# Moving one of two weight chunks behind the turning of the probabilities in a prompt attention

## The chip, the cores and the metric
The kernel runs on 1 core of one Trainium2 chip. The metric is the device time of one execution in microseconds (us), as the median over runs.

## The reference, cut to what matters
One inference step of a decoder trunk with two layers, for a prompt of 256 tokens and for 8 samples of 8 tokens that share all weights. Of each layer the change touches two things that don't depend on each other: the differential attention of the prompt, and the conditioning (a vector times a large matrix, whose slices scale, shift and gate the activations later in the layer).

```python
mod = jax.nn.silu(c) @ ada_w[l] + ada_b[l]
sh1, sc1, g1, sh2, sc2, g2 = [m[:, None, :] for m in jnp.split(mod, 6, axis=-1)]
...
s = jnp.einsum('bqhmd,bkhmd->bhmqk', q, k).astype(jnp.float32) * (DQK_A ** -0.5)
s = s - slopes[None, :, None, None, None] * dist
s = jnp.where(dist >= 0, s, -jnp.inf)
p = jax.nn.softmax(s, axis=-1)
a = p[:, :, 0] - lam * p[:, :, 1]
return jnp.einsum('bhqk,bkhd->bqhd', a.astype(v.dtype), v)
```

## The kernel before, in words
Every engine runs a program written out by hand; the engines meet at semaphores only. The order of the work on an engine is the order of the code. TensorE (PE) runs, in each layer: the input projection, the attention of the prompt, the attention of the samples over their paged cache, the DeltaNet heads, the output projection and the channel mixer.

**The units.** The prompt attention is eight units, `units = [(h, qt) ...]` in the code of PE, 4 heads by 2 query blocks. A unit with qt = 0 (units 0, 2, 4, 6: "even") has 128 keys, one with qt = 1 ("odd") has 256. A unit passes through the engines like this:
- PE, `scores(u)` (L1062): two products of queries and keys into a pair of PSUM banks. They are issued one unit ahead: `scores(u + 1)` stands at the head of unit u.
- DVE, `p_max(u)` (L1961, L1964): distance term and row maximum. On DVE it stands as p_max(u + 1), then p_probs(u).
- ACT (L1539): the two exponentials with their sums.
- DVE, `p_probs(u)` (L1972 to L1976): the weighted difference of the two softmaxes, in `scb`; it counts `s_pA`.
- PE (L1076): waits for `s_pA`, then turns (transposes) the probabilities into PSUM bank 4, one instruction for each 128 keys; counts `s_pT`.
- ACT (L1552): copies them to `ptr`; counts `s_pTc`.
- PE (L1082): waits for that, then the product with the values into bank 5; counts `s_pV`.
- ACT (L1554): copies the result out; counts `s_pO`. On ACT the exponentials of unit u + 1 stand behind it.

**The conditioning chunks.** A chunk is 128 rows by 2048 columns of `ada_w`, 1024 KB, in one of the six places of `ring`. `ada_rows` (L967 to L973) multiplies it: four matmuls, one for each 32-column strip of the array, and each is two instructions in the trace. Sixteen chunks belong to the prompt attention of a layer, two to each unit, k = 2(u % 4) and 2(u % 4) + 1: units 0 to 3 fill bank 6, units 4 to 7 bank 7. Each counts `s_chunk`, and that frees its place: the queue of SyncE (`load`, L544) starts the next load of the ring when the chunk six before has been used. Behind the chunks of this stage stand further loads (six chunks of the next layer's conditioning in layer 0, four of the output projection in layer 1) and then eight pages of the value cache (L603).

**After a bank's eight chunks**, ACT copies it (`mod_rows`, L1469, 128x512), PE turns that (`ada_turn`, L979) and DVE adds the bias (L1861). For bank 6 this happens in unit 4, for bank 7 in unit 7 and behind it.

**Behind the attention** PE waits for the last `s_pO` and goes on to the sample attention: `turn_key` (L1099) turns a page of keys, ACT copies it (L1576), and L1117 multiplies it. The keys come in pages of 256 KB through four buffers, `kring`; GpSimd (POOL, L675) asks for page p when page p - 4 has been turned.

Of the kernel before, what the change touches and what calls it, by code (L numbers as in the profile page):

```python
# [176 lines left out]
def trunk_kernel(nc, x_p, x_s, cache_k, cache_v, st_conv, st_delta, ptab, c_p, c_s, w_in, w_out, lam_p,  # L177
# [3 lines left out]
    with ExitStack() as ctx:  # L181
# [268 lines left out]
        def full(pos, e=0):  # L450

            return s_full[pos % RING], 16 * (pos // RING + 1) + e * (16 * MLP_POS // RING)
# [4 lines left out]
        def ada_pos(l, q, k):  # L457

            if q == 0:
                return k if l == 0 else POS_NEXT + k  # L460
            return POS_ADA[l] + KT * (q - 1) + k
# [246 lines left out]
        def _(pe):  # L708
# [258 lines left out]
            def ada_rows(l, q, k, bank):  # L967
                pos = ada_pos(l, q, k)
                pe.wait_ge(*full(pos))
                for g in range(4):  # L970
                    m = mm(ps[32 * g:32 * g + 32, bank, :], siluC[:, k, :], ring[:, pos % RING, 512 * g:512 * (g + 1)],
                           start=(k == 0), stop=(k == KT - 1))
                m.then_inc(s_chunk, 1)  # L973

            def ada_turn(l, q, bank):
                pe.wait_ge(s_adE, 3 * l + q + 1)
                out = ps[:, bank, 0:144].rearrange("p (g t j) -> p g t j", g=4, t=4)
                for t in range(4):
                    m = mm(out[:, :, t, :], mrow[:, t * P:(t + 1) * P],  # L979
                           ident.rearrange("p (g j) -> p g j", g=4)[:, :, 0:9], start=True, stop=True)  # L980
                m.then_inc(s_adT, 1)
# [7 lines left out]
            for l in range(DEPTH):  # L989
# [60 lines left out]
                def scores(u):  # L1050
                    h, qt = units[u]
                    nk = P * (qt + 1)
                    if u == 0:
                        fill(8, 3)
                        pe.wait_ge(s_kst, l + 1)
                        pe.wait_ge(s_tailc, l + 1)
                        pe.wait_ge(s_l2r, 4 * (l + 1))
                    if u >= 2:
                        pe.wait_ge(s_pM, 8 * l + u - 1)
                    for m_ in range(2):  # L1060
                        r = slice(64 * m_, 64 * m_ + 64)
                        m = mm(ps[:, 2 * (u % 2) + m_, 0:nk], pA[r, h, qt * P:(qt + 1) * P],  # L1062
                               pA[r, 4 + h, 0:nk], start=True, stop=True)
                    m.then_inc(s_pS, 1)

                scores(0)
                for u, (h, qt) in enumerate(units):
                    if u + 1 < 8:
                        scores(u + 1)
                    for k in range(2 * (u % 4), 2 * (u % 4) + 2):  # L1070
                        ada_rows(l, 1 + u // 4, k, 6 + u // 4)
                    pe.wait_ge(s_pA, 8 * l + u + 1)
                    if u >= 1:
                        pe.wait_ge(s_pTc, 8 * l + u)
                    for kb in range(qt + 1):
                        m = tr(ps[:, 4, kb * P:(kb + 1) * P], scb[:, u % 2, kb * P:(kb + 1) * P], ident)  # L1076
                    m.then_inc(s_pT, 1)
                    pe.wait_ge(s_pTc, 8 * l + u + 1)
                    if u >= 1:
                        pe.wait_ge(s_pO, 8 * l + u)  # L1080
                    for kb in range(qt + 1):
                        m = mm(ps[:, 5, 0:P], va[:, kb, h * P:(h + 1) * P], ptr[:, u % 2, kb * P:(kb + 1) * P],  # L1082
                               start=(kb == 0), stop=(kb == qt))
                    m.then_inc(s_pV, 1)
                    if u % 4 == 0 and u:
                        ada_turn(l, 1, 6)
# [325 lines left out]
        def _(act):  # L1412
# [52 lines left out]
            def mod_rows(l, q, bank):  # L1465
                act.wait_ge(s_chunk, ada_pos(l, q, KT - 1) + 1)
                if l or q:
                    act.wait_ge(s_adT, 3 * l + q)
                A(mrow, ps[:, bank, :], ACT.Copy).then_inc(s_adE, 1)  # L1469
# [4 lines left out]
            for l in range(DEPTH):  # L1474
# [59 lines left out]
                for u in range(8):  # L1534
                    h, qt = u // 2, u % 2
                    nk = P * (qt + 1)
                    act.wait_ge(s_pM, 8 * l + u + 1)
                    for m_ in range(2):
                        m = A(scb[:, u % 2, 512 * m_:512 * m_ + nk], scb[:, u % 2, 512 * m_:512 * m_ + nk], ACT.Exp,  # L1539
                              bias=small[:, 100 + 4 * (u % 2) + m_:101 + 4 * (u % 2) + m_],  # L1540
                              accum_out=small[:, 102 + 4 * (u % 2) + m_:103 + 4 * (u % 2) + m_])
                        if m_ == 0:
                            link(m)
                    m.then_inc(s_pE, 1)
                    if u == 4:
                        mod_rows(l, 1, 6)
                    if u == 7:
                        mod_rows(l, 2, 7)
                    act.wait_ge(s_pT, 8 * l + u + 1)
                    if u >= 2:  # L1550
                        act.wait_ge(s_pV, 8 * l + u - 1)
                    A(ptr[:, u % 2, 0:nk], ps[:, 4, 0:nk], ACT.Copy).then_inc(s_pTc, 1)  # L1552
                    act.wait_ge(s_pV, 8 * l + u + 1)
                    A(oA[:, h, qt * P:(qt + 1) * P], ps[:, 5, 0:P], ACT.Copy).then_inc(s_pO, 1)  # L1554

# [808 lines left out]
```

## Time and profile before

| what | us |
|---|---|
| median of 3 runs | 2483.13 (2481.43 to 2488.94) |
| the profiled execution, its own time | 2482.73 |
| its span in the trace | 2481.1 |
| PE busy | 2211.0 (89% of the span) |
| DVE busy | 474.2 (19%) |
| ACT busy | 400.1 (16%) |
| POOL busy | 89.0 (4%) |
| prompt attention of layer 0, by its first scores and the first key turned | 203.8 to 243.7 |
| prompt attention of layer 1, likewise | 1059.6 to 1100.6 |

The span is what the trace covers; the profiled execution's own time is 1.6 us longer. The mean granted clock of PE over the span is 0.952 of full speed. The two stretches that the change touches are together some 81 us, 3.3% of the span.

### The profile page before, as it was taken

What the parts mean: (1) busy time and instruction counts of PE and PEld (TensorE: products, weight loads), DVE (VectorE), ACT (ScalarE), POOL (GpSimd) and SP (SyncE); (2) the same over time, 40 slices, a digit from 0 to 9 for tenths busy, and PEclk for the clock granted to TensorE, in tenths of its full rate; (3) what the DMA queues carried; (4) which work ended last, traced back from release to release, by engine and by line L of the source; (5) the groups of instructions that cost most, each with busy time, mean ns of one, the idle gap of its engine ahead of it and who ended that gap; (6) DMA issues with size and microseconds to landing.
All of it is one profiled execution on the core that took longest, in us unless ns stands there. A gap on an engine that the chain in (4) does not pass through costs nothing.

```text
span 2481.1 us, 35774 instructions
## 1 busy us (share of the span) xinstructions
PE 2211.0 (89%) x14379; PEld 1593.1 (64%) x14380; DVE 474.2 (19%) x1119; ACT 400.1 (16%) x822; POOL 89.0 (4%) x165
## 2 busy tenths in 40 slices
PE   5997778898999989977788959999799989999996
PEld 2773446885776767634487749974699548737743
DVE  2134114432000023231153340000100010000002
ACT  2114432202000021134322030000100000000002
POOL 0000320000000000003100000000000000000000
PEclk9999988979999999999798989999899999998998
DMA  8437874122333233387701026886487859996991
GB/s 274 152 111 283 272 267 153 39 85 67 120 119 111 96 102 119 102 306 252 231 1 39 34 94 233 299 281 233 158 286 261 300 202 340 393 387 227 361 389 64
DMA packets 217550, 486.42 MB, mean 196 GB/s; under 512 B 15072, under 2 KB 94636, under 8 KB 211218
## 3 DMA queue, kind: packets, MB, share of 16 engines
q1 hardware_dynamic: 202706, 430.80, 49.2%
q0 software_dynamic: 13792, 46.74, 5.6%
q10 hardware_dynamic: 864, 6.29, 0.6%
q8 instruction: 127, 2.08, 0.4%
q14 instruction: 61, 0.50, 0.1%
HBM read 474.81 MB, written 8.98 MB: 195 GB/s over the span
## 4 chain that ended last, share of the span: by engine, by line
PE 74%; DMA 8%; DVE 7%; ACT 4%; issue 4%; SPq 1%; POOL 0%; POOLq 0%; DVEq 0%; ACTq 0%
PE ps L735 19%; PE ps L812 16%; PE ps L879 9%; PE ps L778 4%; DMA region<-in_cache_k_dram 4%; PE ps L849 3%; PE ps L923 2%; PE ps L792 2%; PE ps L899 2%; PE ps L1016 2%; DMA ring<-in_moe_w_down_dram 2%; DMA region<-in_cache_v_dram 2%; PE ps L729 1%; PE ps L714 1%; DMA ring<-in_moe_w_up_dram 1%
## 5 line engine op out<-in xcount | busy, mean ns | idle before, releaser
L812 PE MATMUL ps<-region,ring 128*128 128x224 f32 (+1 forms) x2816 | 435.8, 315 | 6.2 <-DMA ring<-in_moe_w_up_dram 6.2
L812 PEld LDWEIGHTS ps<-region,ring 128*128 128x128 f32 x2816 | 423.7, 191 | 26.5 <-issue 24.1
L735 PE MATMUL ps<-hT,ring 128*128 128x320 f32 x1472 | 397.0, 433 | 5.3 <-ACT hT L1434 5.3
L735 PEld LDWEIGHTS ps<-hT,ring 128*128 128x128 f32 x1472 | 279.4, 190 | 121.9 <-ACT hT L1434 5.9
L879 PE MATMUL ps<-ring,big 128*128 128x512 f32 (+1 forms) x528 | 234.7, 600 | 6.1 <-DMA ring<-in_moe_w_down_dram 6.1
L879 PEld LDWEIGHTS ps<-ring,big 128*128 128x128 f32 (+1 forms) x528 | 94.2, 182 | 138.2 <-issue 128.3
L1099 PE MATMUL ps<-C,region 128*128 128x128 f32 x512 | 87.5, 299 | 36.1 <-DMA region<-in_cache_k_dram 35.2
L2200 DVE TENSOR_TENSOR big<-hT,ps 128x896 f32<-128x896 f32 (+3 forms) x24 | 19.8, 827 | 476.4 <-PE ps L812 476.4
L675 POOL DMA_DIRECT2D region<-in_cache_k_dram x128 | 70.4, 550 | 901.3 <-PE ps L1099 865.4
L729 PE MATMUL ps<-mean,onesm 128*128 128x128 f32 x690 | 97.4, 294 | 2.7 <-ACT ctmp L1518 1.7
L1099 PEld LDWEIGHTS ps<-C,region 128*128 128x128 f32 x512 | 57.7, 148 | 63.3 <-DMA region<-in_cache_k_dram 51.1
L729 PEld LDWEIGHTS ps<-mean,onesm 128*128 128x128 f32 x690 | 90.2, 206 | 10.9 <-issue 4.3
L778 PE MATMUL ps<-big,ring 128*128 128x320 f32 x352 | 95.0, 433 | 1.0 <-DVE big L2174 1.0
L1576 ACT ACTIVATE region<-ps 128x512 f32<-128x512 f32 x128 | 75.2, 595 | 92.4 <-PE ps L1099 92.2
L849 PE MATMUL ps<-ring,region 128*32 128x256 f32 (+2 forms) x960 | 86.8, 418 | 0.0
L778 PEld LDWEIGHTS ps<-big,ring 128*128 128x128 f32 x352 | 66.8, 190 | 29.2 <-DVE big L2174 1.5
L792 PE MATMUL ps<-region 128*128 128x256 f32 (+2 forms) x192 | 44.4, 401 | 37.8 <-issue 37.8
L735 PE MATMUL ps<-mixT,ring 128*128 128x320 f32 x256 | 69.2, 432 | 0.0
L792 PEld LDWEIGHTS ps<-region 128*128 128x128 f32 x192 | 39.5, 228 | 43.4 <-issue 39.8
L1117 PE MATMUL ps<-region 128*32 128x128 f32 x1024 | 57.2, 297 | 10.8 <-ACT region L1576 6.2
L1149 PE MATMUL ps<-region 128*32 128x128 f32 x1024 | 51.7, 306 | 16.8 <-DMA region<-in_cache_v_dram 14.4
L1728 ACT ACTIVATE hT<-ps 128x896 f32<-128x896 f32 (+3 forms) x24 | 17.0, 708 | 286.8 <-PE ps L812 286.8
(343 smaller groups left out, 2013.4 us busy)
## 6 DMA issues: line engine op xcount, KB each, us to landing
ring<-in_moe_w_up_dram SPq DMA_DIRECT2D x144, 1024.0 KB, 8.0
ring<-in_moe_w_down_dram SPq DMA_DIRECT2D x80, 1024.0 KB, 9.5
ring<-in_ada_w_dram SPq DMA_DIRECT2D x42, 1024.0 KB, 6.6
region<-in_cache_k_dram POOLq DMA_DIRECT2D x128, 256.0 KB, 4.5
region<-in_cache_v_dram SPq DMA_DIRECT2D x128, 256.0 KB, 4.6
ring<-in_w_in_dram SPq DMA_DIRECT2D x28, 1024.0 KB, 5.3
ring<-in_moe_w_up_dram SPq DMA_DIRECT2D x32, 768.0 KB, 5.8
ring<-in_dense_w_up_dram SPq DMA_DIRECT2D x22, 1024.0 KB, 5.1
```

The lines of the kernel that those rows point to most:

```text
L675: pool.dma_start(kring[:, p % 4, :], cache_k[l, bass.ds(pg, 1)].rearrange("o k h d -> (o k) (h d)")).then_inc(s_kf[p % 4], 16)
L729: mm(ps[:, b, 0:P], onesm[:], mean1[:], start=True, stop=True)
L735: m = mm(ps[:, b + o, 0:n], w[:, k, o * P:(o + 1) * P], rhs[:, k, 0:n], start=(first and k == 0), stop=(last and k == nk - 1))
L778: m = mm(ps[:, 2 * d + o, 0:NTOK], w[:, k, o * P:(o + 1) * P], ff[:, f0 + k, :], start=(i == 0 and k == 0), stop=(i == 2 and k == nf - 1))
L792: m = mm(ps[:, k, 0:N], hrow[:, t, k * P:(k + 1) * P], Sel[:, t, 0:N], start=(t == 0), stop=(t == 2))
L812: m = mm(ps[:, 2 * part + t // 2, 256 * (t % 2):256 * (t % 2) + n], w[:, kk, t * P:(t + 1) * P], XE[:, k, t0:t0 + n], start=(k == 0 and t ...
L849: m = mm(ps[M * g:M * (g + 1), 4 + part, 0:n], x, w[:, kk, n * g:n * (g + 1)], start=(k == 0), stop=(k == KT - 1))
L879: m = mm(ps[0:nr, 2 * r + h, :], ff[:, f, r0:r0 + nr], w[:, ff_, 512 * h:512 * (h + 1)], start=(f == 0), stop=(f == FT - 1))
L1099: m = tr(ps[:, n % 2, h * P:(h + 1) * P], kring[:, n % 4, h * P:(h + 1) * P], ident)
L1117: m = mm(ps[32 * h:32 * h + 32, 2 + p // 4, (p % 4) * P:(p % 4 + 1) * P], qbd[:, a, h, :], ktb[:, n % 2, h * P:(h + 1) * P], start=(a == 0 ...
L1149: m = mm(out(h), ptb[:, p, 32 * h:32 * h + 32], vring[:, p, h * P:(h + 1) * P], start=(p == 0), stop=False)
L1576: A(ktb[:, n % 2, :], ps[:, n % 2, :], ACT.Copy).then_inc(s_ktA, 1)
```

## The change
Of the two chunks of a unit, the first stays where both stood, between the scores of the next unit and the wait for the probabilities. The second goes behind the turning of the probabilities, in front of the wait for their copy and the product with the values. On ACT, the copy of bank 7 in unit 7 goes behind the copy of the turned probabilities, since its last chunk is now issued later. The lines below L1071 shift by one or two in the new kernel.

```diff
@@ -1067,14 +1067,14 @@
                 for u, (h, qt) in enumerate(units):
                     if u + 1 < 8:
                         scores(u + 1)
-                    for k in range(2 * (u % 4), 2 * (u % 4) + 2):
-                        ada_rows(l, 1 + u // 4, k, 6 + u // 4)
+                    ada_rows(l, 1 + u // 4, 2 * (u % 4), 6 + u // 4)
                     pe.wait_ge(s_pA, 8 * l + u + 1)
                     if u >= 1:
                         pe.wait_ge(s_pTc, 8 * l + u)
                     for kb in range(qt + 1):
                         m = tr(ps[:, 4, kb * P:(kb + 1) * P], scb[:, u % 2, kb * P:(kb + 1) * P], ident)
                     m.then_inc(s_pT, 1)
+                    ada_rows(l, 1 + u // 4, 2 * (u % 4) + 1, 6 + u // 4)
                     pe.wait_ge(s_pTc, 8 * l + u + 1)
                     if u >= 1:
                         pe.wait_ge(s_pO, 8 * l + u)
@@ -1544,12 +1544,12 @@
                     m.then_inc(s_pE, 1)
                     if u == 4:
                         mod_rows(l, 1, 6)
-                    if u == 7:
-                        mod_rows(l, 2, 7)
                     act.wait_ge(s_pT, 8 * l + u + 1)
                     if u >= 2:
                         act.wait_ge(s_pV, 8 * l + u - 1)
                     A(ptr[:, u % 2, 0:nk], ps[:, 4, 0:nk], ACT.Copy).then_inc(s_pTc, 1)
+                    if u == 7:
+                        mod_rows(l, 2, 7)
                     act.wait_ge(s_pV, 8 * l + u + 1)
                     A(oA[:, h, qt * P:(qt + 1) * P], ps[:, 5, 0:P], ACT.Copy).then_inc(s_pO, 1)
```

PE, units 0 and 1 of layer 0, before (scores L1062, chunks L971, turning L1076, product with the values L1082):

```order
 L1062 MATMUL ps<-big 128x256 x2
 L971 MATMUL ps<-ring,siluC 32x512 x8
 L1076 MATMUL ps<-C,region 128x128
 L1082 MATMUL ps<-region,arena 128x128
 L1062 MATMUL ps<-big 128x128 x2
 L971 MATMUL ps<-ring,siluC 32x512 x8
 L1076 MATMUL ps<-C,region 128x128 x2
 L1082 MATMUL ps<-region,arena 128x128 x2
```

And the same two units of the change, where the turning is L1075:

```order
 L1062 MATMUL ps<-big 128x256 x2
 L971 MATMUL ps<-ring,siluC 32x512 x4
 L1075 MATMUL ps<-C,region 128x128
 L971 MATMUL ps<-ring,siluC 32x512 x4
 L1082 MATMUL ps<-region,arena 128x128
 L1062 MATMUL ps<-big 128x128 x2
 L971 MATMUL ps<-ring,siluC 32x512 x4
 L1075 MATMUL ps<-C,region 128x128 x2
 L971 MATMUL ps<-ring,siluC 32x512 x4
 L1082 MATMUL ps<-region,arena 128x128 x2
```

Four of the eight matmuls of a unit now stand between the turning and the product with the values; nothing is added or left out, and the same holds in all sixteen units.

ACT in unit 7 of layer 0 (exponentials L1539, copy of the turned probabilities L1552, in the change L1550, copy of the bank L1469, copy of the result L1554):

```order
 L1539 ACTIVATE region,small<-region,small 128x256 x2
+L1550 ACTIVATE region<-ps 128x256
 L1469 ACTIVATE arena<-ps 128x512
-L1552 ACTIVATE region<-ps 128x256
 L1554 ACTIVATE region<-ps 128x128
```

The copy of the bank stood ahead of the copy of the turned probabilities and now stands between it and the copy of the result.

## Rows read from the trace of the kernel before

**Rows 1.** Waits of PE in the prompt attention of layer 0: total us, times, longest us.
```profile
PE ps L1076 <- DVE region L1976: 6.8, 7, 2.4
PE ps L1082 <- ACT region L1552: 3.4, 8, 0.5
```
**Rows 2.** Timeline, layer 0, units 0 to 2: start us, duration us, instructions.
```profile
208.96 0.33 PE L1076 MATMUL ps<-C,region 128*128 128x128 f32 x1 [2.39 <-DVE region L1976]
209.66 0.49 PE L1082 MATMUL ps<-region,arena 128*128 128x128 f32 x2 [0.37 <-ACT region L1552]
...
212.45 0.48 DVE L1976 SCALAR_TENSOR_TENSOR region<-region,small 128x256 f32<-128x256 f32 x1
...
212.99 0.44 PE L1076 MATMUL ps<-C,region 128*128 128x128 f32 x2 [0.57 <-DVE region L1976]
...
213.90 0.71 PE L1082 MATMUL ps<-region,arena 128*128 128x128 f32 x4 [0.47 <-ACT region L1552]
...
215.18 1.92 PE L971 MATMUL ps<-ring,siluC 128*32 128x512 f32 x16
...
217.85 0.33 PE L1076 MATMUL ps<-C,region 128*128 128x128 f32 x1 [0.75 <-DVE region L1976]
```
**Rows 3.** The chunk matmuls by source line, whole execution: duration ns min/median/max.
```profile
L971 PE MATMUL ps<-ring,siluC x384: 592/592/1062, 34.4 to 1096.8; 128*32 128x512 f32 x192
```
**Rows 4.** Timeline, layer 0: 128-wide products followed by 32-wide ones.
```profile
245.46 0.66 PE L1099 MATMUL ps<-C,region 128*128 128x128 f32 x4
246.05 0.16 PEld L1117 LDWEIGHTS ps<-region 128*32 128x32 f32 x8 [0.17 <-issue]
```
**Rows 5.** Timeline, layer 0, units 4 and 5.
```profile
226.74 0.33 PE L1076 MATMUL ps<-C,region 128*128 128x128 f32 x1 [0.75 <-DVE region L1976]
...
229.41 3.20 PE L971 MATMUL ps<-ring,siluC 128*32 128x512 f32 x16
...
231.49 0.48 DVE L1976 SCALAR_TENSOR_TENSOR region<-region,small 128x256 f32<-128x256 f32 x1
...
232.53 0.44 PE L1076 MATMUL ps<-C,region 128*128 128x128 f32 x2
```
**Rows 6.** Timeline, layer 1, units 0 and 1.
```profile
1064.72 0.38 PE L1076 MATMUL ps<-C,region 128*128 128x128 f32 x1 [2.39 <-DVE region L1976]
...
1066.92 3.64 PE L971 MATMUL ps<-ring,siluC 128*32 128x512 f32 x16
...
1068.72 0.48 DVE L1976 SCALAR_TENSOR_TENSOR region<-region,small 128x256 f32<-128x256 f32 x1
...
1070.49 0.69 PE L1076 MATMUL ps<-C,region 128*128 128x128 f32 x2
```
**Rows 7.** Timeline, layer 0, unit 7 and the first keys turned.
```profile
240.50 0.60 ACT L1469 ACTIVATE arena<-ps 128x512 f32<-128x512 f32 x1 [0.49 <-PE ps L971]
...
241.42 0.44 PE L1076 MATMUL ps<-C,region 128*128 128x128 f32 x2 [0.99 <-DVE region L1976]
...
242.88 0.98 PE L979 MATMUL ps<-C,arena 128*128 128x36 f32 x8
...
243.69 1.07 PE L1099 MATMUL ps<-C,region 128*128 128x128 f32 x8
```
**Rows 8.** Chain of waits, layer 0: start us, us, what.
```profile
244.98 6.72 DMA region<-in_cache_k_dram
```
**Rows 9.** Chain of waits, layer 1.
```profile
1101.93 6.13 DMA region<-in_cache_k_dram
```
**Rows 10.** Key page loads by line, 200 to 262 us.
```profile
DMA to landing us min/median/max: 2.9/5.2/6.9
```
**Rows 11.** Key page loads by line, 1060 to 1120 us.
```profile
DMA to landing us min/median/max: 2.9/4.6/6.1
```
**Rows 12.** Windows: stretch, length, busy PE, PEld, DVE, ACT, POOL; granted clock, DMA share, GB/s.
```profile
250.00:255.00 5.00, 3.26 (x24) 1.84 (x24) 0.00 (x0) 1.07 (x2) 0.54 (x1) 0.50 1.04 401
...
1065.00:1070.00 5.00, 4.63 (x23) 1.60 (x22) 2.03 (x7) 1.64 (x6) 0.00 (x0) 0.50 0.73 280
```

## The prediction

> **What bounds the kernel now.** The page gives PE 89% of the span, but the change touches two stretches of 40 us only, so what decides is which wait ends last there. I first read PE's waits in the stretch of layer 0. In front of the turning of the probabilities PE waits 6.8 us for DVE; in front of the product with the values it waits 3.4 us for ACT's copy, at most 0.5 us at a time [rows 1]. So the PE is not the bound. The loop from one turning to the next is: turning, ACT copy, product with the values, then two branches. One is the scores of unit u + 2, whose maximum DVE must take before it can make the probabilities of unit u + 1. The other is the copy of the result on ACT, with the exponentials of unit u + 1 queued behind it. Both start at the product with the values.
>
> Then the timeline. A turning starts at 208.96, the next at 212.99, the third at 217.85: 4.03 us after an even unit, 4.86 us after an odd one [rows 2]. The product starts 0.70 us after the turning in an even unit and 0.91 us in an odd one. Probabilities end at 212.93 and the turning starts at 212.99, 0.06 us later, after PE had stood idle 0.57 us [rows 2]. In that order both chunks are hidden in the DVE wait, and only 0.4 to 0.5 us of idle time is left in front of the product.
>
> Last, what comes behind: the chain of waits goes through a key page that takes 6.72 us to land in layer 0 and 6.13 us in layer 1 [rows 8, 9]. It is asked for when PE has turned the first page, and at that time the DMA engines are full: share 1.04 from 250 to 255 us [rows 12].
>
> **What the change does, step by step.** No instruction is added or left out. Sixteen chunks out of 32 leave a place in which they were covered by a longer wait (by 0.57 to 0.99 us beyond the chunks) and go into a gap of 0.37 to 0.47 us. Taking them from the first place brings nothing: the turning waits for DVE, not for PE. Two places excepted, below.
>
> *Length of a chunk.* Two chunks take 1.92 us, a single matmul 0.59 us [rows 2, 3]. That is four groups of matmuls 0.44 us apart ((1.92 - 0.59) / 3), so one chunk is 0.59 + 0.44 = 1.03 us. At the half clock two take 3.64 us with single ones of 1.06 us, so groups are 0.86 us apart and one chunk is 1.92 us [rows 3, 6].
>
> *What stands around it.* When PE goes from the full array to 32-column strips, the new instructions start 0.07 us before the old ones' shown end: 245.46 + 0.66 = 246.12 against 246.05 [rows 4]. The other way it is the same: the chunks end at 1070.56, the turning starts at 1070.49 [rows 6]. I take both changes so. The chunk then starts 0.33 - 0.07 us after the turning of an even unit, and the product 1.03 - 0.07 us later: 1.22 us after the turning instead of 0.70, **+0.52 us**. In an odd unit the turning is 0.44 us long: 1.33 instead of 0.91, **+0.42 us**. The Trainium skill (TensorEngine Tiling (Array Packing), Key Properties) says that changing the tiling mode drains TensorE. By that rule the two new changes per unit cost what the last sums give, and without it they would cost the rival's sum below; the rows just read agree with the rule, since 0.07 us before the end is not overlap of whole matmuls.
>
> *Layer 0.* Units 0, 2 and 6 pass on 0.52 each (1.56), units 1, 3 and 5 pass on 0.42 each (1.26). Between units 4 and 5 PE was the bound for once, at a lower clock: the probabilities ended at 231.97, ready for 232.03, but the turning started at 232.53, when the two chunks of 3.20 us were over [rows 5]. With one chunk there that 0.50 us is regained and the 0.52 us lost: 0.02. At the end, the last chunk is over 0.37 + 1.03 = 1.40 us after the last turning; the bank copy of 0.60 us [rows 7] begins some 0.05 us later (2.05), the turning of the bank 0.05 us after that (2.10), and the keys 0.81 us after that (243.69 - 242.88): 2.91 instead of 243.69 - 241.42 = 2.27, 0.64 us. Before, the bank copy lay ahead of the turning and cost nothing. Together 1.56 + 1.26 + 0.02 + 0.64 = **3.5 us**.
>
> *Layer 1.* Unit 0 meets the half clock: granted 0.50 from 1065 to 1070 us [rows 12]. Before, PE was late there: probabilities ended at 1069.20, the turning started at 1070.49, 1.23 us later than it could. Now the chunk delays the product to 0.38 + 1.92 - 0.14 = 2.16 us after the turning, 1.46 us later than 0.70. Less the 1.23 us: 0.23. Units 2, 4 and 6 1.56, units 1, 3, 5 1.26, end 0.64: **3.7 us**.
>
> *Waits and queues.* Queued behind the moved chunk on PE are the product and the next scores, which is what is priced above. Its ring place comes free later, by about 4 us for the second chunk of each unit. SyncE's queue asks for the next loads later by that, in order; the chunks themselves are not waited for in this stage (no DMA among PE's waits [rows 1]), so I cost this at nothing. The cover is the six places of the ring. The same queue's value pages are asked for about 4 us later and are used after the first keys of the sample attention, so nothing either.
>
> *What is given back.* The key page is now asked for 3.5 and 3.7 us later, while the ring loads that fill the DMA engines end later by less, as these engines are saturated and only the start of their backlog moves. So the page should land faster than in 6.72 and 6.13 us. Bounds: nothing faster at all, or the 2.9 us that is the fastest in either stretch. I take the medians of these stretches, 5.2 and 4.6 us [rows 10, 11], since other loads and the value pages still run beside it: 1.5 us back in each layer.
>
> *Sum.* 3.5 + 3.7 - 3.0 = +4.2 us on the profiled execution's 2482.73: 2486.9. That execution lies 0.4 us under the median of the three runs, so the median to expect is **2487.3**. This is +0.17%; about 0.3% (7.4 us) is what a measurement of this kernel can tell from no change.
>
> **The rivals.**
> - *Slower: the key page gives nothing back, and the clock falls early in layer 0 too.* PE's idle time ahead of the first turning grows from 2.39 us by nearly a chunk (0.9 us), to about 3.3 us, and in layer 1 the clock fell right after these 2.39 us, in layer 0 it did not [rows 2, 6]. The first unit of layer 0 would then take what that of layer 1 takes, 5.77 + 0.23 = 6.00 us instead of 4.03 + 0.52 = 4.55: 1.4 us more. With 3.0 us not given back: 7.2 + 1.4 = 8.6, so 2491.7. It decides if the first awaited key page still takes over 6 us; for it speak the value pages that compete with it, against it the saturated backlog. The Trainium skill (TensorE: Matmul & The Clock Gate, Part 1) says that an idle engine is set to half its clock and that the point is set by a counter that doesn't start with the kernel; two equal gaps with different outcomes agree. Chance 0.25.
> - *No drain between shapes.* If a chunk starts as soon as turnings follow each other (0.11 us, (0.66 - 0.33) / 3 [rows 4]) and the product follows after 0.88 us, even units lose 0.29 and odd ones 0.19 us, the end 0.49, unit 4 of layer 0 gains 0.21 and unit 0 of layer 1 loses nothing: 1.72 + 1.93 = 3.65 us, less 3.0: +0.65, 2483.8. Against it: rows 4 and 6. Chance 0.10.
> - *Hidden whole by the key page.* If it lands in 2.9 us, 3.8 + 3.2 us come back: +0.2, 2483.3. For it: the backlog is shorter when it is asked for. Against: DMA share 1.04 up to 255 us. Chance 0.08.
> - *The clock holds in layer 1.* Unit 0 takes 4.55 instead of 6.00 us: 1.4 us less than forecast, 2485.9. Chance 0.06.
>
> **How the numbers follow.** The forecast keeps 0.51. The likeliest time is 2487.3. The range reaches from just under the cases with all given back, 2482.5, to just over the slower rival, 2492.5: the runs of one kernel alone differ by some us, and no more than 2 in 10 is left outside. Slower by over 0.3% means above 2490.6: the slower rival, plus a little from the forecast with a poor page: 0.27. Faster by over 0.3%, below 2475.7, has no mechanism here, as the wait that is shortened (PE's own) was not the one that ended last, except for 0.50 and 1.23 us: 0.03. The rest, 0.70, is within.
>
> **What would show it.** The product with the values should start 1.2 us after an even turning and 1.3 us after an odd one, with no wait for ACT left ahead of it; PE's wait for the probabilities should grow by nearly a chunk a unit; steps of about 4.55 and 5.28 us from turning to turning; the first turned key 3.5 us later in layer 0; the awaited key page near 5 us. I am wrong if the steps stay at 4.03 and 4.86 us, if PE waits for the ring, or if the clock is halved over several units, which would add about a microsecond to each.

## The result, and the profile after

The median over 22 runs each is 2491.81 us for the changed kernel and 2479.62 us for the kernel before. The ratio of the two on the same chips is 1.0042, with a 95% interval of 1.0030 to 1.0054: 10.4 us slower (7.4 to 13.4). The two medians differ by 12.2 us; what follows goes by the ratio. The runs of the kernel before spread from 2472.42 to 2489.55 us, so the three runs and the profiled execution the prediction started from (2483.13 and 2482.73 us) lay 3.5 and 3.1 us above its median, and the profiled execution of the changed kernel, 2489.52 us with a span of 2487.9 us, lies 2 us below its own. The two spans, of one execution each, differ by 6.8 us only; what a stage costs is therefore read from the stages, and what the whole costs from the ratios.

First the timeline of the changed kernel in layer 0, units 0 and 1 and the turning of unit 2 (answers to [rows 2]; the turning is L1075 now, its copy L1550):

```profile
209.11 0.48 PE L1075 MATMUL ps<-C,region 128*128 128x128 f32 x1 [3.25 <-DVE region L1976]
...
209.51 1.93 PE L971 MATMUL ps<-ring,siluC 128*32 128x512 f32 x8
...
211.38 0.80 PE L1082 MATMUL ps<-region,arena 128*128 128x128 f32 x2
...
215.18 0.69 PE L1075 MATMUL ps<-C,region 128*128 128x128 f32 x2 [0.41 <-DVE region L1976]
...
217.66 1.22 PE L1082 MATMUL ps<-region,arena 128*128 128x128 f32 x4
...
222.18 0.33 PE L1075 MATMUL ps<-C,region 128*128 128x128 f32 x1 [1.61 <-DVE region L1976]
```

The gap ahead of the first turning is 3.25 us instead of 2.39. The chunk behind it takes 1.93 us, against 1.03 us reckoned at full clock and 1.92 at half, so this is the half clock, and the product with the values starts 2.27 us after the turning. The two steps are 6.07 and 7.00 us, where they were 4.03 and 4.86. The granted clock of these stretches says the same (windows, columns as in [rows 12]):

```profile
205.00:210.00 5.00, 1.75 (x13) 0.39 (x9) 3.77 (x14) 1.27 (x5) 0.00 (x0) 0.87 0.62 211
210.00:215.00 5.00, 4.76 (x22) 1.21 (x14) 1.91 (x7) 1.36 (x5) 0.00 (x0) 0.50 0.51 164
215.00:220.00 5.00, 4.82 (x26) 1.93 (x26) 0.50 (x3) 1.43 (x6) 0.00 (x0) 0.60 0.93 300
```

From unit 2 on the clock is full (granted 1.00 in every stretch from 219 to 250 us), and the plain price of the change can be read (timeline, units 2 and 3):

```profile
222.18 0.33 PE L1075 MATMUL ps<-C,region 128*128 128x128 f32 x1 [1.61 <-DVE region L1976]
...
223.43 0.49 PE L1082 MATMUL ps<-region,arena 128*128 128x128 f32 x2
...
226.76 0.44 PE L1075 MATMUL ps<-C,region 128*128 128x128 f32 x2 [1.43 <-DVE region L1976]
...
228.13 0.71 PE L1082 MATMUL ps<-region,arena 128*128 128x128 f32 x4
```

The product starts 1.25 us after an even turning and 1.37 after an odd one (223.43 - 222.18, 228.13 - 226.76), and the even step is 226.76 - 222.18 = 4.58 us. The odd one, from 226.76 to the next turning at 232.08, is 5.32. The waits of PE in this stage answer to [rows 1]:

```profile
PE ps L1075 <- DVE region L1976: 13.3, 8, 3.2
```

The wait for ACT's copy is gone from PE's list and the wait for DVE has doubled, from 6.8 to 13.3 us: PE now arrives earlier for a work that is ready later. At the end of the stage (timeline, unit 7, answers to [rows 7]):

```profile
247.51 0.44 PE L1075 MATMUL ps<-C,region 128*128 128x128 f32 x2 [1.85 <-DVE region L1976]
...
249.01 0.60 ACT L1469 ACTIVATE arena<-ps 128x512 f32<-128x512 f32 x1 [0.64 <-PE ps L971]
...
249.66 1.08 PE L979 MATMUL ps<-C,arena 128*128 128x36 f32 x8
...
250.57 1.07 PE L1099 MATMUL ps<-C,region 128*128 128x128 f32 x8
```

The keys are turned 3.06 us after the last turning instead of 2.27. And the awaited key pages in the chain of waits, layer 0 and layer 1 (answer to [rows 8, 9]):

```profile
251.85 6.73 DMA region<-in_cache_k_dram
...
1111.85 5.64 DMA region<-in_cache_k_dram
```

In layer 0 the page takes as long as before, in layer 1 0.5 us less. By stages, in us:

| | before | after |
|---|---|---|
| prompt attention, layer 0 (first scores to first keys) | 39.90 | 46.63 |
| sample attention, layer 0 (to its first sum of squares) | 136.32 | 134.69 |
| prompt attention, layer 1 | 41.09 | 46.81 |
| sample attention, layer 1 | 136.37 | 134.13 |

The two changed stages are 12.45 us longer, the two behind them 3.87 us shorter; the rest of the span, in which nothing is changed, is 1.8 us shorter. These are one execution each. The sample stage scatters by itself: over six profiled kernels in which both chunks stand where they stood (the kernel before and five of the experiments below) it takes 133.0 to 140.1 us, so differences of 1.6 and 2.2 us in one pair of profiles show nothing yet.

### The profile page after: what moved, and what is told of

Same layout as the page of the kernel before. It is cut to its first block, busy times and chain, and to the rows that moved or that the text cites. A ratio compares the mean times of both kernels' runs of the same rounds, so it can differ in the third digit from the quotient of the medians.

```text
span 2487.9 us, 35774 instructions
## 1 busy us (share of the span) xinstructions
PE 2211.2 (89%) x14379; PEld 1588.3 (64%) x14380; DVE 474.0 (19%) x1119; ACT 400.1 (16%) x822; POOL 88.0 (4%) x165
## 4 chain that ended last, share of the span: by engine, by line
PE 74%; DMA 8%; DVE 7%; ACT 4%; issue 4%; POOLq 0%; SPq 0%; POOL 0%; DVEq 0%; ACTq 0%
PE ps L735 19%; PE ps L812 16%; PE ps L879 9%; PE ps L778 4%; DMA region<-in_cache_k_dram 3%; PE ps L849 3%; PE ps L923 2%; PE ps L792 2%; PE ps L899 2%; PE ps L1016 2%; DMA ring<-in_moe_w_down_dram 2%; PE ps L729 1%; DMA ring<-in_moe_w_up_dram 1%; DMA region<-in_cache_v_dram 1%; PE ps L719 1%
```

## The experiments

Two causes offered themselves: the chunk on the loop at full clock (the forecast's), and the half clock in the first two units, brought on by the longer gap. The rival to the second is that the half clock falls there by chance, and the cost is spread evenly over the units.

**Only units 2 to 7, and only units 0 and 1.** The second chunk of the other units goes back ahead of the wait; in the second kernel ACT is as before too. The edit of the first, against the changed kernel (the second has `u < 2` in place of `u >= 2`):

```diff
                     ada_rows(l, 1 + u // 4, 2 * (u % 4), 6 + u // 4)
+                    if not (u >= 2):
+                        ada_rows(l, 1 + u // 4, 2 * (u % 4) + 1, 6 + u // 4)
...
-                    ada_rows(l, 1 + u // 4, 2 * (u % 4) + 1, 6 + u // 4)
+                    if u >= 2:
+                        ada_rows(l, 1 + u // 4, 2 * (u % 4) + 1, 6 + u // 4)
```

> Only units 2 to 7 have the moved chunk; units 0 and 1 are as before. Theory (two costs): on the loop a moved chunk costs about 0.5 us a unit at full clock, and in units 0 and 1 the longer gap of 3.25 us brings the half clock on top. Then the gap ahead of the first turning is 2.4 us again, units 0 and 1 take 4.0 and 4.9 us in layer 0, units 2 to 7 take 4.58 and 5.31 us by turns, the stage of layer 0 is 2.5 to 3 us longer than before, that of layer 1 3 to 3.5, and the whole is 2 to 6 us slower than before. Rival (one cost, evenly spread over the units, the half clock in both layers by chance): three quarters of the 10 us, 7 to 8 us slower.

> Only units 0 and 1 have the moved chunk; units 2 to 7 and ACT are as before. Theory (two costs): the gap ahead of the first turning is 3.25 us, the clock falls to half right behind it in both layers, units 0 and 1 take about 6.1 and 7.1 us, and the whole is 4 to 7 us slower than before, though only two of eight units are changed. Rival (one even cost): a quarter of the 10 us, 2 to 3 us slower, and full clock in units 0 and 1 in at least one layer.

Measured: 1.0030 (1.0016 to 1.0043), 7.4 us slower, for units 2 to 7; 1.0012 (0.9998 to 1.0025), 3 us, for units 0 and 1. On the times alone the rival, one even cost, came out better, and both times lie outside the forecasts of the theory of two costs. In one thing the profiles speak against the rival, which expected full clock in at least one layer: with units 0 and 1 alone changed, the clock does fall behind the gap of 3.25 us in both layers; PE in the stretches that hold unit 0:

```profile
210.00:215.00 5.00, 4.51 (x23) 1.52 (x23) 1.17 (x5) 1.64 (x6) 0.00 (x0) 0.66 0.55 184
...
1065.00:1070.00 5.00, 4.53 (x27) 1.57 (x26) 2.03 (x7) 1.75 (x6) 0.00 (x0) 0.75 0.88 269
```

It comes back sooner than in the changed kernel, though: steps of 5.93 and 5.31 us in layer 0, 5.15 and 5.32 in layer 1. And with units 2 to 7 alone changed the gap is 2.4 us and layer 1 falls all the same (5.86 us for unit 0), as it did in the kernel before. So part of the clock's cost is paid without the change as well, and only the difference can be charged to it. Units 2 to 7 alone make the stages 2.55 us (layer 0) and 4.61 us (layer 1) longer than in the profile before, 7.2 us together, close to the 7.4 us measured.

**Filling the gap.** Idle matmuls of the full shape (128x128; what they write is read by nobody before it is overwritten) ahead of the first turning of each layer, in the changed kernel and in the kernel before:

```diff
+                    if u == 0:
+                        fill(28, 5)
                     pe.wait_ge(s_pA, 8 * l + u + 1)
```

> The changed kernel with 28 idle matmuls of 128x128 (into a bank that nobody reads) ahead of the first turning of each layer, which fill about 3 us of the 3.25 us gap. Theory (two costs): the clock stays at full, units 0 and 1 take 4.58 and 5.31 us, each stage is about 3 to 4 us shorter than in the changed kernel, and the whole is 5 to 7 us faster than it, 3 to 6 us slower than before. Rival (the clock there does not depend on the gap): no change against the changed kernel, 10 us slower than before.

> The kernel before with 20 idle matmuls ahead of the first turning of each layer, filling about 2.1 of the 2.4 us. Theory (the gap makes the clock fall, by luck at 2.4 us, always at 3.25 us): full clock in units 0 and 1 of both layers, the stage of layer 1 about 2 us shorter (39 us), the whole 1 to 3 us faster than before. Rival (the gap of 2.4 us has nothing to do with it): the same time as before, within 1 us.

Measured: 1.0040 (1.0026 to 1.0054) and 1.0009 (0.9993 to 1.0025). Neither is the gain expected, and the fault was the number of idle matmuls: each is two instructions in the trace and takes 0.227 us (from the first of the 28 to the turning behind them are 6.35 us):

```profile
206.36 6.52 PE L729 MATMUL ps<-mean,onesm 128*128 128x128 f32 x56
```

The first turning came 3.0 us later in each layer, with 20 of them 2.1 us later. But the steps of units 0 and 1 were at full clock in all four stages (4.53 and 5.32 us in the changed kernel, 3.97 and 4.86 in the kernel before). With fewer of them, 13 and 10:

> The changed kernel with 13 idle matmuls ahead of the first turning. The 28 of the earlier run took 6.35 us (0.227 us each) and pushed the first turning out by 3.0 us a layer, which is why that run could not show a gain; 13 take 2.95 us and end inside the gap of 3.3 us. Theory (two costs: chunk on the loop, half clock after the gap): first turning where it was (5.17 us after the scores), units 0 and 1 at 4.55 and 5.3 us, stages of 43.5 to 44 us in both layers, the whole 4 to 6 us slower than before and so 5 us faster than the changed kernel. Rival (even cost, clock of no account): still 9 to 10 us slower than before.

> The kernel before with 10 idle matmuls (2.3 us) ahead of the first turning, which with 20 was pushed out by 2.1 us a layer and came out 2 us slower. Theory: first turning where it was, all steps at full clock, stages of 39.0 us, the whole 1 to 3 us faster than before. Rival: same as before.

Measured: 1.0015 (1.0000 to 1.0030), 3.7 us slower than before, and 0.9982 (0.9968 to 0.9997), 4.5 us faster. The timeline of the first, layer 1:

```profile
1067.91 3.17 PE L729 MATMUL ps<-mean,onesm 128*128 128x128 f32 x26
1071.22 0.33 PE L1077 MATMUL ps<-C,region 128*128 128x128 f32 x1 [0.15 <-DVE region L1978]
1071.48 1.06 PE L971 MATMUL ps<-ring,siluC 128*32 128x512 f32 x8
1072.48 0.49 PE L1084 MATMUL ps<-region,arena 128*128 128x128 f32 x2
```

The chunk takes 1.06 us and the stage is 43.47 us; the kernel before with the gap filled has stages of 39.07 us in both layers. Those two are the change at full clock throughout: 43.47 - 39.07 = 4.40 us a layer. The runs with too many idle matmuls give the same in layer 1: 46.45 - 41.12, less the 0.94 us by which the first turning is later in the former, is 4.39 us.

In layer 1 the changed kernel against itself with the gap filled is 46.81 - 43.47 = 3.3 us of half clock. Layer 0 of the filled kernel met the half clock in units 2 and 3 instead (steps 4.81 and 6.94 us) and its stage is 46.12 us, against 46.63 with the gap open. So filling the first gap does not keep the half clock away from the rest of the stage, and over both layers the stages are 3.85 us shorter. In time it is 1.0042 against 1.0015, each against the kernel before: 6.7 us, of which the two intervals together leave about 5 us either way.

With the steps at full clock known on both sides, the 12.45 us by which the two stages grew can be split. At full clock the change costs 4.40 us in each, 8.8 together. The half clock added 3.2 and 3.35 us to the steps of units 0 and 1 of the changed kernel, and in the profile before it had cost 0.8 us in layer 0 (unit 4) and 2.0 us in layer 1 (units 0 and 1). The difference, 3.7 us, is what the clock added between these two profiles. About seven tenths of the growth is the chunk on the loop, then, and three tenths the clock.

Counted over the profiled stages of all kernels here, in units 0 and 1: with a gap of 3.25 us the clock fell in 6 of 6, with 2.4 us in 7 of 10, with the gap filled in 0 of 12. That filling the gap keeps the half clock away from these two units is shown. That the step from 2.4 to 3.25 us brings it on more often is not: were the chance the same at both, the three stages that kept the full clock would all lie among the ten in about one case of five. What the Trainium skill says (TensorE: Matmul & The Clock Gate, Part 1), that idleness halves the clock and that the moment depends on a counter that runs on its own, agrees with the 7 of 10. It doesn't account for the falls inside the filled stages, of which more below.

**Is it the drain?** By a drain is meant that PE finishes its matmuls before the shape of the tile changes. Four idle matmuls of the full shape, about as long as a chunk, in the gap of units 0 to 3 of the kernel before, both chunks where they were:

```diff
                     m.then_inc(s_pT, 1)
+                    if u < 4:
+                        fill(4, 7)
                     pe.wait_ge(s_pTc, 8 * l + u + 1)
```

> The kernel before with 4 idle matmuls of the full 128x128 shape (0.9 us, about the length of a chunk) between the turning and the product with the values in units 0 to 3; both chunks stay where they were. Without a change of shape the product should start about 0.11 + 0.91 = 1.02 us after an even turning and 1.13 after an odd one, against 1.25 and 1.36 with the chunk: if so, the two changes of shape cost the 0.23 us between them. Theory of the loop: steps grow by the same 0.33 and 0.22 us. If the start is 1.25 us here too, changes of shape cost nothing. Time: 2.2 us slower than before, or 0 to 3 with noise.

Measured, at full clock: the product starts 1.06 us after an even turning and 1.17 after an odd one, against 1.25 and 1.37 with the chunk. Timeline, layer 0, unit 0:

```profile
209.31 0.33 PE L1076 MATMUL ps<-C,region 128*128 128x128 f32 x1 [2.38 <-DVE region L1978]
...
209.47 1.06 PE L729 MATMUL ps<-mean,onesm 128*128 128x128 f32 x8
...
210.37 0.39 PE L1084 MATMUL ps<-region,arena 128*128 128x128 f32 x2
```

The two changes of shape cost about 0.19 us a unit, 0.04 us less than expected. It is a reading by difference, as the chunk and the four idle matmuls differ in more than their shape: a chunk that others follow takes up 0.88 us by the prediction's reckoning, four idle matmuls 0.91. The steps grew by 0.26 and 0.16 us to 4.29 and 5.02, less than the 0.36 and 0.26 us by which the product started later; its record is 0.10 us shorter here (0.39 against 0.49 us) and the scores follow it 0.10 us sooner. The time was 0.9987 (0.9975 to 0.9999), 3.2 us faster, where 2.2 us slower was forecast and the steps' growth makes 1.7 us: a miss that stays unexplained. Intervals of some 3 us either way that just clear 1 are weak evidence here, and so is the gain of 4.5 us above.

**What a late end costs.** Idle matmuls behind the last unit of the kernel before, in both layers, 17 and then 34:

```diff
                 ada_turn(l, 2, 7)
+                fill(17, 3)
```

> The kernel before with 17 idle matmuls (3.9 us) behind the last unit of each layer, ahead of the first keys turned; nothing else moves. It measures what a delay of the end of the stage costs the whole. If the awaited key page gives back what the prediction said (1.5 us a layer): 4.5 to 5 us slower than before. If a delay goes through whole: 7 to 8 us slower. If the page hides it: under 1 us.

> The kernel before with 34 idle matmuls (7.7 us) behind the last unit of each layer, twice those of the earlier run, which cost 3.2 us for 7.8 us of delay with an interval as wide as itself. If a fixed part is given back (about 2 us a layer, as the sample stage's 136.7 us against 134.4 us in the changed kernel suggests): 15.4 - 4 = 11 to 12 us slower than before. If it all goes through: 15 us. If a share of four tenths goes through: 6 us.

Measured: 1.0013 (0.9997 to 1.0029), 3.2 us for 7.8 us of delay (in the profile of this run layer 0 met the half clock in the idle matmuls themselves, and its delay was 7.1 us instead of 3.9); 1.0051 (1.0032 to 1.0069), 12.7 us for 15.4 us. The second says that most of a delay goes through; whether any of it is given back lies within the interval (2.7 us, some 5 either way). In its profile PE's wait for the first awaited page falls from 4.32 and 3.74 us to 2.43 and 0.45:

```profile
PE ps L1100 <- DMA region<-in_cache_k_dram: 11.5, 12, 2.4
```

against 17.0 us in the same stage of layer 0 before. The waits for the keys do get shorter, but that stage as a whole doesn't: 136.73 us against 136.32, as PE was busy 5.2 us longer with the same instructions. In layer 1 it is 131.33 us against 136.37. With one interval reaching to 7.2 us and the other from 7.9, how much of a delay of 4 us alone is given back stays open.

**The tail.** Unit 7 as before on PE and on ACT, the rest changed (the same condition as above with `u < 7`):

> The changed kernel with unit 7 as before: its second chunk ahead of the turning and the copy of bank 7 ahead of the copy of the turned probabilities. It prices the tail. The first keys should be turned 2.27 us after the last turning instead of 3.06 us; all else as in the changed kernel, with half clock in units 0 and 1. Time: 1 to 2 us faster than the changed kernel, 8 to 9 us slower than before. If the tail's length is the key page's in any case: no difference.

Measured: 1.0028 (1.0014 to 1.0043), 7 us slower than before. The keys follow the last turning by 2.27 us in layer 1 and 2.35 in layer 0, and the stages are 45.95 and 46.02 us instead of 46.63 and 46.81: the tail is 0.7 to 0.8 us a layer. In time, 1.0028 against 1.0042 isn't told apart by the intervals.

**Can both be beaten?** The filled gap, and the turning of bank 6 taken from the loop (on DVE, not shown here, the bias of bank 6 goes behind the probabilities of unit 5):

```diff
+                    if u == 5:
+                        ada_turn(l, 1, 6)
...
+                    if u == 0:
+                        fill(10, 5)
...
-                    if u % 4 == 0 and u:
-                        ada_turn(l, 1, 6)
```

> A version that may beat both: the kernel before with the 10 idle matmuls ahead of the first turning, and the turning of bank 6 taken out from between unit 4's product and the next scores: it goes behind the scores issued in unit 5, and its bias on DVE behind unit 5's probabilities. The step from unit 4 to 5, 4.97 us at full clock, should become 4.03 us, each stage 38.1 to 38.3 us instead of 39.07. Time: 3 to 7 us faster than before, 1 to 2 us faster than with the idle matmuls alone. If the turning only moves the wait, the sum of steps 4 to 6 stays at 13.86 us and the time at about 4 us faster.

Measured: 0.9991 (0.9975 to 1.0008). A miss: the step from unit 4 to 5 is 6.03 and 5.98 us instead of 4.03. The clock fell there in both layers, and with the turning ahead of two chunks at half clock PE became the bound:

```profile
228.64 1.27 PE L979 MATMUL ps<-C,arena 128*128 128x36 f32 x8
229.84 3.37 PE L971 MATMUL ps<-ring,siluC 128*32 128x512 f32 x16
233.14 0.44 PE L1080 MATMUL ps<-C,region 128*128 128x128 f32 x2
```

Whether the late turning pays at full clock isn't answered. Last, the gap filled with nine instead of ten:

> Near repeat of the kernel before with a filled gap, 9 idle matmuls (2.0 us) instead of 10, to see whether its gain over the kernel before holds. If it does: full clock in units 0 and 1 of both layers, stages of 39.07 us, 2 to 5 us faster than before. If the first result was luck of the runs: within 1 us of before.

Measured: 0.9998 (0.9983 to 1.0013). Units 0 and 1 are at full clock, but units 4 and 5 met the half clock in both layers (5.85 us, 5.65 and 5.06) and the stages are 39.95 us. In front of that fall PE had not been idle for longer than 0.76 us at a time since the scores of unit 0 (timeline, layer 0, unit 4):

```profile
227.23 0.33 PE L1078 MATMUL ps<-C,region 128*128 128x128 f32 x1 [0.76 <-DVE region L1978]
...
229.73 3.42 PE L971 MATMUL ps<-ring,siluC 128*32 128x512 f32 x16
```

So the changed kernel is beaten by both filled kernels, but that filling the gap beats the kernel before isn't shown: one run says 4.5 us, the other nothing.

## Why the prediction was right or wrong, point by point

- **What bounds the stage: right.** The chunks were hidden in PE's wait for DVE, and the wait removed was not the one that ended last. PE's wait for DVE doubled and the stage grew.
- **Length of a chunk and the changes of shape: right.** The product was forecast at 1.22 and 1.33 us after the turning and came at 1.25 and 1.37; steps forecast at 4.55 and 5.28 us came at 4.58 and 5.32. The rival without a drain falls: with the chunk it would have had 0.99 and 1.10 us. The idle matmuls, which change no shape, gave 1.06 and 1.17. Small as the misses are (0.03 and 0.04 us), they add up with the tail's: at full clock throughout the same terms make 3.98 us a layer, measured 4.40.
- **Unit 4 of layer 0:** forecast +0.02 us, measured 5.53 against 5.79 us. In the new profile the clock was full there, so the 0.56 us of the move stood against a slow unit of before; at full clock on both sides it is 5.53 against 4.97.
- **The tail: mis-sized a little.** 0.64 us forecast, 0.79 measured (3.06 - 2.27). The bank's turning began 2.15 us after the last turning of probabilities instead of 2.10, and the keys came 0.91 us behind it instead of 0.81.
- **The clock in units 0 and 1: the step that failed.** The sum took units 0 and 1 of layer 0 at full clock and charged unit 0 of layer 1 with 0.23 us. Measured, unit 0 took 6.07 us in both layers, as the rival had it (6.00), and unit 1 too ran at half clock, 7.00 and 7.18 us instead of 5.28, which neither had. Over the steps at full clock that is 1.5 + 1.7 us in layer 0 and, against the 5.77 and 5.12 us of before, 0.3 + 2.1 us in layer 1. A chunk at half clock takes nearly twice as long (1.93 us) on the loop itself, which the forecast said of unit 0 of layer 1 only. On balance the sum let the change gain 0.8 us where PE had been slow (0.50 in unit 4 of layer 0, 0.29 in unit 0 of layer 1), and the half clock cost 3.7 us more than before. The prediction's own sign of being wrong, a clock halved over several units, was met.
- **What is given back: the place was wrong, the size stays open.** 1.5 us a layer were taken from the awaited key page, which in fact took as long as before in layer 0 and 0.5 us less in layer 1. The sample stage as a whole was 1.6 and 2.2 us shorter, near the forecast, but one pair of profiles can't show it. Over more of them the stage has a mean of 136.5 us in the six kernels with both chunks where they stood (133.0 to 140.1) and of 134.8 us in four with the chunks moved, in all units or all but the last (133.2 to 136.2). That is some 1.7 us a layer, with a scatter as large as itself. Where it comes back isn't shown: of the 1.6 us in layer 0, PE's waits make up 1.3, yet its waits for keys were longer (19.0 us against 17.0).
- **The sum.** 4.2 us forecast; 12.45 us of stages less 3.87 us is 8.6 us by the profiles, and the ratio says 10.4. The median of 2491.81 us lies inside the range, but with some luck. The three runs that the forecast started from lay 3.5 us above the kernel's median. As a change from them the range was -0.6 to +9.4 us, and the 10.4 us by the ratio (7.4 to 13.4) lie just beyond its end. The slower rival had half of the mechanism (the early half clock in layer 0, given 0.25). Its 8.6 us met those of the profiles by errors that cancel: it left out unit 1 and let nothing come back. The trace of before showed the fall in one of two stages at 2.4 us (7 of 10 with the later runs), so a gap no shorter deserved better than one chance in four.

## What to carry to other kernels

Before moving work from one gap of an engine to another, compare the length of the work with the wait it leaves and the wait it goes to: here a chunk of 1.03 us left a place with 0.57 to 0.99 us of idle time beyond it and went into one of 0.37 to 0.47, and the surplus went straight onto the loop. On TensorE the half clock counts as well. Behind a gap of 3.25 us it came in 6 of 6 stages and behind 2.4 us in 7 of 10, and where it came, the moved work stood on the loop at nearly twice its length. Before trusting a difference read from two profiles, read the same stage in every profile at hand: here the unchanged stage behind scattered by 7 us.

## What the runs showed of the hardware that was not expected

- The clock's fall can't be put down to one gap: filled, it kept away from units 0 and 1 in 12 of 12 stages, and turned up between units 2 and 5 in 6 of these 12. Since the scores of unit 0 PE had not been idle for longer than 1.61 us at a time in any of these 6 before the fall, and in the 4 without moved chunks not for longer than 0.76 us. What brings the fall about there stays open.
- An idle 128x128 float32 matmul takes 0.227 us at full clock (28 of them 6.35 us) and is two instructions in the trace.
- Two changes of tile shape around a group of matmuls cost about 0.19 us together (1.25 against 1.06 us).
